# A fused encoder kernel: the attention weight chunks of units 1 to 3 are multiplied ten gathered rows apart, q and k first, v last

## Chip, core and metric

The kernel runs on one NeuronCore of a Trainium2 chip. TensorE (PE) multiplies matrices, VectorE (DVE), ScalarE (ACT) and GpSimd (POOL) do the elementwise work, SyncE (SP) issues the loads of weights, and GpSimd issues the gathers. The metric is the device time of one execution, in microseconds. Units of time below are microseconds unless marked ns.

## The reference

A trunk of two layers over 256 tokens of width 1024, all in float32. Cut to what matters:

```python
for l in range(DEPTH):                       # 2
    cols = rms_norm(x, norm_mix[l]) @ w_in[l]
    y_a = diff_attention(cols[:, :1536], ...)    # q, k, v: 512 columns each
    y_b = s5_mixer(cols[:, 1536:1792], ...)      # complex state space, scan, GLU
    y_c = rwkv7_mixer(cols[:, 1792:], ...)       # delta-rule state, chunked
    x = x + concat(y_a, y_b, y_c) @ w_out[l]
    x = x + peer_ffn(rms_norm(x, norm_ffn[l]), ...)

def peer_ffn(h):                             # per token: 8 heads x top 16 of 128*128 experts
    act = gelu(dot(u_tab[expert], h))        # 128 rows of u, 4 KB each
    return sum((gate * act) * v_tab[expert]) # 128 rows of v, 4 KB each
```

The rows of `u_tab` and `v_tab` are picked per token: 256 tokens x 256 rows x 4 KB x 2 layers is 537 MB, most of what the kernel moves.

## The kernel before, in words

A **unit** is one layer of one tile of 128 tokens; there are four, 0 to 3. A unit consists of mixing (the three branches and `w_out`), of PEER's product-key search, and of its **gather**: 256 indirect DMAs, each of one slot for all 128 tokens (128 x 4 KB = 512 KB), called rows here, numbered 0 to 255 in a unit. The first 20 rows are u rows, then u and v alternate. VectorE takes the dot product of every u row with the token (L2036, one instruction of 128x1024); TensorE adds up most v rows with diagonal weights (L2740 and L2743, into PSUM), VectorE a few.

Rows land in `arena`, a **ring of 16 slots**. GpSimd issues row g (L671) once the engine that used row g-16 is done with it. GpSimd does nothing else in these stretches.

While the rows of unit n-1 are gathered, the mixing and the search of unit n are woven in between. Every engine runs a generator of unit n's steps that stops at named points (`yield "da0"`), and a table `ROWS_BY` gives each name a row of the gather of unit n-1: the steps of that name run on that engine just before the work of that row. "Unit 1" below means the mixing of unit 1, woven into the rows of unit 0's gather (in the trace some 150 to 540), unit 2 into unit 1's, unit 3 into unit 2's. So the order of each engine is fixed in the program.

Weights come in **chunks** of 1 MB (one per unit is 0.5 MB) through `wring`, a ring of three slots, loaded by SyncE (L568) in the order of `RPLAN`: bc0 to bc4 (S5 and RWKV columns), da0 to da5 (attention columns, two chunks each for v, q and k), `probs` (no load: the softmax's probabilities live in that slot), out0 to out3 (`w_out`), then PEER's query weights. A chunk's load is issued when the chunk three places before it has been multiplied on TensorE. So the load of da0 waits for bc2, that of da3 for da0, that of out0 for da4, that of out1 for da5, and that of out2 for the attention that reads `probs`.

TensorE multiplies an attention chunk in `to_rows` (L2133, eight matmul records in the trace). `da0, da1` are v, `da2, da3` q, `da4, da5` k in units 1 to 3. Before, the rows of da0 to da5 lie 3 to 5 apart, together behind bc4 by some 20 rows. `s5_input`, `lora`, `s5_output`, `s5_glu` and `s5_sum` are TensorE's steps of the other branches between them; `values` on ScalarE copies v out of PSUM.

Of the kernel before, what the change touches and what calls it, by code (L numbers as in the profile page):

```python
# [49 lines left out]
BC_NAMES = ("bc0", "bc1", "bc2", "bc3", "bc4")  # L50
DA_NAMES = ("da0", "da1", "da2", "da3", "da4", "da5")
# [18 lines left out]
PLAN = []  # L70
for _n in range(UNITS):
    PLAN += [(_n, name) for name in BC_NAMES + DA_NAMES + ("probs",) + OUT_NAMES]
    if _n == 0:
        PLAN += [(_n, "q0"), (_n, "keys")] + [(_n, name) for name in Q_NAMES[1:]]
        continue
    if _n % TILES == 0:
        PLAN.append((_n, "keys"))
    PLAN += [(_n, name) for name in Q_NAMES]
# [15 lines left out]
for _s in range(SLOTS - LEAD):  # L94
# [25 lines left out]
        "glud": 103, "gss": 104, "abkr": 108, "mats": 108, "masked": 119, "p1": 123, "c1": 125, "u1":  # L120
        133, "d1": 133, "p2": 135, "c2": 137, "u2": 137, "d2": 137, "p3": 139, "c3": 142, "u3": 146,
        "d3": 146, "p4": 155, "c4": 155, "u4": 155, "d4": 156, "p5": 156, "c5": 157, "u5": 160, "d5":
        160, "rhs": 161, "rhsd": 162, "st": 162, "sta": 163, "sz": 163, "szd": 164, "oss": 165, "sa":
        165, "saa": 166, "y": 170, "yd": 172, "mean": 175, "dev": 180, "var": 181, "vara": 185,
# [4 lines left out]
    {  # L129
        "exp0": 0, "gate0": 5, "square": 7, "scale": 8, "turn": 8, "turned": 22, "late_t3a": 30,  # L130
# [4 lines left out]
        "tanh": 103, "glud": 106, "gss": 108, "abkr": 111, "mats": 113, "masked": 121, "p1": 124,  # L135
# [3 lines left out]
        "oss": 158, "sa": 159, "saa": 160, "y": 165, "yd": 169, "mean": 169, "dev": 170, "var": 170,  # L139
# [5 lines left out]
    {  # L145
# [5 lines left out]
        "glud": 84, "gss": 85, "abkr": 87, "mats": 89, "masked": 98, "p1": 101, "c1": 101, "u1": 105,  # L151
        "d1": 106, "p2": 108, "c2": 108, "u2": 112, "d2": 116, "p3": 120, "c3": 125, "u3": 130, "d3":
        130, "p4": 130, "c4": 133, "u4": 133, "d4": 133, "p5": 133, "c5": 134, "u5": 137, "d5": 138,
        "rhs": 140, "rhsd": 141, "st": 142, "sta": 143, "sz": 144, "szd": 146, "oss": 148, "sa": 150,
        "saa": 151, "y": 157, "yd": 157, "mean": 160, "dev": 160, "var": 160, "vara": 160, "outd":
# [7 lines left out]
        "exp4": 145, "gate4": 156},  # L163
# [51 lines left out]
def build_program(nc, A, out):  # L215
    ctx = ExitStack()
    with ctx:
# [127 lines left out]
        def quad(i):  # L345
            return bank[i][:, :].rearrange("p (a t) -> p a t", t=P)
# [18 lines left out]
        def s5_in(n, hf):  # L365

            return (quad(6), quad(7)) if n == 0 else ((quad(0), quad(1)), (quad(2), quad(5)))[hf]
# [6 lines left out]
        def kk_bank(n):  # L374

            return 3 if n else 7

        def v_bank(n):

            return 3 if n else 5  # L380
# [297 lines left out]
        def _(act):  # L678
# [64 lines left out]
            def mixing(n, layer, t):  # L743
# [55 lines left out]
                def turned_q():  # L799

                    act.wait_ge(qkT_ps, 2 * n + 1)
                    A_(qT[:, :, :], quad(qkb[0]), ACT.Copy).then_inc(qT_ok, 1)
                    act.wait_ge(qT_ok, n + 1)
# [50 lines left out]
                def values():  # L854

                    chunk_used(act, n, "da1" if n else "da5")
                    A_(v_tok[:, t, :], bank[v_bank(n)][:, :], ACT.Copy).then_inc(v_ok, 1)
                    act.wait_ge(v_ok, n + 1)
# [188 lines left out]
                yield "da2"  # L1047
                lora_inputs()
                values()
                yield "da5"  # L1050
# [11 lines left out]
                turned_q()  # L1062
                yield "abkr"
# [131 lines left out]
        def _(dve):  # L1195
# [130 lines left out]
            def mixing(n, layer, t):  # L1326
# [442 lines left out]
                def beside_rows():  # L1769
# [10 lines left out]
                    yield "da0"  # L1780
                    s5_turn(0)
                    yield "da1"
                    token_shift()
                    yield "da2"
                    s5_turn(1)
                    yield "da3"
# [3 lines left out]
                    yield "da4"  # L1790
                    s5_scan(1)
                    yield "da5"
# [282 lines left out]
        def _(pe):  # L2075
# [72 lines left out]
            def mixing(n, layer, t):  # L2148
# [393 lines left out]
                to_eight(n, "bc4", 2)  # L2542
                yield "bu"
                if n == TILES:
                    pe.wait_ge(tables_ok, 5)
                pe.wait_ge(raw_ok, 3 * n + 1)
                s5_input(0)
                yield "da0"
                pe.wait_ge(raw_ok, 3 * n + 3)
                s5_input(1)  # L2550
                to_rows(n, "da0", v_bank(n))
                yield "da1"
                to_rows(n, "da1", v_bank(n))
                yield "da2"
                pe.wait_ge(z_ok, 2 * n + 1)
                to_rows(n, "da2", qkb[0])
                yield "da3"
                to_rows(n, "da3", qkb[0])
                yield "da4"
                pe.wait_ge(z_ok, 2 * n + 2)  # L2560
                pe.wait_ge(v_ok, n + 1)
                lora()
                to_rows(n, "da4", qkb[1])
                yield "da5"
                to_rows(n, "da5", qkb[1])
                yield "sy"
                pe.wait_ge(raw_ok, 3 * n + 3)
                s5_output()
                yield "glu"
                s5_glu()  # L2570
                yield "tanh"
                pe.wait_ge(lora_ok, n + 1)
                spread("kk")
                qk_turns()
                yield "gss"
# [208 lines left out]
```

## Time and profile before

| | |
|---|---|
| Median of three runs | 1682.13 us (1680.4 to 1685.87) |
| Span of the profiled execution | 1679.1 us |
| Busy: PE / DVE / POOL / ACT | 1333.9 / 1342.8 / 1137.7 / 406.2 us |
| Moved by DMA | 639.62 MB, mean 381 GB/s |

The page gives no time of the profiled execution besides its span; the span lies 3.0 us below the median. No engine is busy for the whole span: stretches with different limits follow each other four times, once for every gather, so that the stretches have to be read one by one. In the stretches, a window's DMA share of about 1.03 and some 405 to 409 GB/s is the most that any shows; less than that is a dip. The idle time of an engine is told with what ended it.

### The profile page before, as it was taken

The page shows a single profiled execution, that of the slowest core. Times are in us where ns is not written, and L with a number is a line of the kernel's source. Part 1 is how long each engine was busy: PE and PEld are TensorE (multiplying, and loading weights), DVE is VectorE, ACT ScalarE, POOL GpSimd, SP SyncE. Part 2 cuts the span into 40 slices and gives each one's busy share as a digit, 9 for nine tenths or more (in the row PEclk, how much of TensorE's full clock was granted, in tenths as well). Part 3 has the DMA queues.
Part 4 walks back from the last instruction along what each step waited for, and adds up shares of the span by engine and source line. Part 5 has one row for each costly group of instructions (what it writes and reads, how often), then busy time and mean ns, then how long its engine had stood idle before and what let it go on. Part 6 is the DMA issues. An engine that isn't in the chain of part 4 may idle for free. (4 is left out here: it accounts for less than half of the span.)

```text
span 1679.1 us, 18073 instructions
## 1 busy us (share of the span) xinstructions
PE 1333.9 (79%) x5530; PEld 770.2 (46%) x5530; DVE 1342.8 (80%) x3353; ACT 406.2 (24%) x984; POOL 1137.7 (68%) x1043
## 2 busy tenths in 40 slices
PE   7997989689798499877987589977988937666658
PEld 6666644345464264445564264444445412222223
DVE  7859999986678899997758898996668888677663
ACT  5432123233112222333220231423121122001010
POOL 1005776777675767777767767778777777777773
PEclk9998999889998799898999889998999969988889
DMA  8389999999999999999999999999999999999997
GB/s 268 122 267 365 408 406 405 389 347 395 405 404 403 379 405 405 408 351 366 398 406 409 404 405 404 408 361 344 400 405 409 410 409 410 409 410 409 409 410 312
DMA packets 202147, 639.62 MB, mean 381 GB/s; under 512 B 22666, under 2 KB 39940, under 8 KB 202052
## 3 DMA queue, kind: packets, MB, share of 16 engines
q0 software_dynamic: 147728, 537.72, 81.9%
q1 hardware_dynamic: 49628, 99.92, 16.2%
q10 hardware_dynamic: 4696, 0.83, 0.2%
q8 instruction: 45, 0.74, 0.2%
q14 instruction: 50, 0.41, 0.1%
HBM read 637.35 MB, written 1.05 MB: 380 GB/s over the span
## 5 line engine op out<-in xcount | busy, mean ns | idle before, releaser
L671 POOL DMA_INDIRECT arena<-in_peer_u_dram,expert x512 | 566.4, 1106 | 299.4 <-issue 138.5
L671 POOL DMA_INDIRECT arena<-in_peer_v_dram,expert x512 | 563.6, 1101 | 201.6 <-issue 136.6
L2740 PE MATMUL bank<-arena,diag 128*128 128x512 f32 x768 | 443.0, 661 | 206.8 <-DMA arena<-in_peer_v_dram,expert 141.7
L2036 DVE SCALAR_TENSOR_TENSOR arena<-arena,normed 128x1024 f32<-128x1024 f32 x364 | 436.0, 1225 | 72.4 <-DMA arena<-in_peer_u_dram,expert 67.1
L2743 PE MATMUL bank<-arena,diag 128*128 128x512 f32 x768 | 423.3, 635 | 0.0
L2740 PEld LDWEIGHTS bank<-arena,diag 128*128 128x128 f32 x768 | 141.0, 206 | 400.5 <-issue 342.6
L2743 PEld LDWEIGHTS bank<-arena,diag 128*128 128x128 f32 x768 | 158.2, 206 | 207.1 <-issue 207.1
L2034 DVE SCALAR_TENSOR_TENSOR arena<-arena,bank 128x1024 f32<-128x1024 f32 x148 | 177.1, 1220 | 81.1 <-DMA arena<-in_peer_u_dram,expert 80.1
L1165 ACT ACTIVATE diag<-ident,weight 128x128 f32<-128x128 f32 x384 | 131.0, 392 | 235.7 <-DVE weight L2053 139.3
L2047 DVE SCALAR_TENSOR_TENSOR x<-arena,weight,x 128x1024 f32<-128x1024 f32 x96 | 123.4, 1285 | 21.5 <-DMA arena<-in_peer_v_dram,expert 20.0
L2117 PEld LDWEIGHTS bank<-h_cm,wring 128*128 128x128 f32 x768 | 92.3, 198 | 11.7 <-issue 6.6
L2117 PE MATMUL bank<-h_cm,wring 128*128 128x128 f32 x768 | 92.4, 281 | 4.3 <-DMA wring<-in_w_in_dram 4.3
L1169 ACT ACTIVATE dots<-dots 128x16 f32<-128x16 f32 x32 | 6.9, 216 | 340.0 <-DVE arena L2036 177.3
L2133 PE MATMUL bank<-wring,h_cm 128*128 128x512 f32 x192 | 88.0, 603 | 0.0
L2141 PE MATMUL bank<-wring,h_cm 128*128 128x512 f32 x128 | 58.2, 599 | 0.1
L2102 PE MATMUL bank<-h_cm,wring 128*128 128x128 f32 x384 | 48.1, 288 | 9.4 <-DMA wring<-in_peer_w_q_dram 4.5
L2133 PEld LDWEIGHTS bank<-wring,h_cm 128*128 128x128 f32 x192 | 36.2, 193 | 42.2 <-issue 41.7
L2102 PEld LDWEIGHTS bank<-h_cm,wring 128*128 128x128 f32 x384 | 47.3, 204 | 13.3 <-issue 8.4
L2043 DVE SCALAR_TENSOR_TENSOR bank<-arena,weight,bank 128x1024 f32<-128x1024 f32 x30 | 38.7, 1289 | 14.1 <-DMA arena<-in_peer_v_dram,expert 13.2
L1169 ACT ACT_TABLE_LOAD x24 | 30.8, 1283 | 70.0 <-DVE arena L2036 42.3
L1950 DVE SCALAR_TENSOR_TENSOR work<-work 128x64 f32<-128x64 f32 (+1 forms) x304 | 39.4, 204 | 0.7
L2141 PEld LDWEIGHTS bank<-wring,h_cm 128*128 128x128 f32 x128 | 23.6, 190 | 25.7 <-issue 25.5
(494 smaller groups left out, 1519.4 us busy)
## 6 DMA issues: line engine op xcount, KB each, us to landing
wring<-in_w_in_dram SPq DMA_DIRECT2D x40, 1024.0 KB, 11.6
wring<-in_peer_w_q_dram SPq DMA_DIRECT2D x25, 1024.0 KB, 12.9
wring<-in_w_out_dram SPq DMA_DIRECT2D x16, 1024.0 KB, 9.6
arena<-in_peer_u_dram,expert POOLq DMA_INDIRECT x512, 11.9
arena<-in_peer_v_dram,expert POOLq DMA_INDIRECT x512, 13.7
arena<-in_peer_w_q_dram SPq DMA_DIRECT2D x7, 1024.0 KB, 11.9
wring<-in_w_in_dram SPq DMA_DIRECT2D x4, 512.0 KB, 15.4
x<-in_x_dram SPq DMA_DIRECT2D x2, 512.0 KB, 7.4
```

The source lines that it names most:

```text
L671: nc.gpsimd.indirect_dma_start(out=rows[g % RING], out_offset=None, in_=tables[kind], in_offset=bass.IndirectOffsetOnAxis(ap=expert[:, n % ...
L1165: A_(diag[:, p % DIAGS, :], ident[:, :], ACT.Copy, scale=weight[:, slot:slot + 1]).then_inc(s_diag, 1)
L1950: last = stt(picks[c // 8][:, c % 8, :].rearrange("p (a b) -> p a b", b=TOPK), places, float(c), ids, ALU.is_equal, ALU.mult)
L2034: ins = stt(row2, row2, 1.0, hb_psum[n], ALU.mult, ALU.mult, accum_out=dots[:, slot:slot + 1])
L2036: ins = stt(row, row, 1.0, hb, ALU.mult, ALU.mult, accum_out=dots[:, slot:slot + 1])
L2047: ins = stt(x[:, t, :], row, weight[:, slot:slot + 1], x[:, t, :], ALU.mult, ALU.add)
L2102: last = mm(bank[b0 + j][:, 0:P], w[:, k, P * j:P * j + P], source[:, 4 * part + k, :], start=part == 0 and k == 0, stop=part == 1 and k == 3)
L2117: last = mm(bank[b0 + j % 4][:, at:at + P], w[:, k, P * j:P * j + P], source[:, 2 * part + k, :], start=False, stop=part == 3 and k == 1 a ...
L2133: last = mm(bank[b0][:, :], h_cm[:, 4 * part + k, :], w[:, k, :], start=part == 0 and k == 0, stop=part == 1 and k == 3)
L2141: last = mm(bank[4 + half_][:, :], mixed[:, OUT_K[name] + k, :], w[:, k, 512 * half_:512 * half_ + 512], start=name == "out0" and k == 0, ...
L2740: half = mm(bank[6][:, :], d, row[:, 0:512], start=first, stop=end)
L2743: mm(bank[7][:, :], d, row[:, 512:1024], start=first, stop=end).then_inc(s_pe_used, 1)
```

## The change

It concerns units 1 to 3; unit 0 stays.

- The chunks are loaded and multiplied in the order da2, da3, da4, da5, da0, da1 (`PLAN`): q and k, then v. What each holds stays. So the load of da2 waits for bc2, that of da5 for da2, that of da0 for da3, that of da1 for da4, that of out0 for da0, that of out1 for da1.
- Their rows, and those of bc1 to bc4, change in `ROWS_BY`:

| unit | | bc0 | bc1 | bc2 | bc3 | bc4 | da2 | da3 | da4 | da5 | da0 | da1 |
|---|---|---|---|---|---|---|---|---|---|---|---|---|
| 1 | before | 17 | 31 | 41 | 41 | 46 | 73 | 76 | 79 | 82 | 67 | 70 |
| 1 | now | 17 | 24 | 31 | 38 | 44 | 51 | 61 | 70 | 78 | 90 | 102 |
| 2 | before | 32 | 38 | 38 | 45 | 46 | 72 | 76 | 80 | 85 | 66 | 69 |
| 2 | now | 22 | 26 | 30 | 34 | 40 | 47 | 56 | 65 | 75 | 93 | 104 |
| 3 | before | 12 | 14 | 14 | 14 | 19 | 52 | 56 | 60 | 64 | 46 | 49 |
| 3 | now | 12 | 14 | 16 | 19 | 22 | 32 | 41 | 50 | 58 | 70 | 81 |

- Steps of VectorE and ScalarE that stood under the names da0 to da5 get names of their own (`z0`, `shift`, `z1`, `kk`, `scan`, `back`; `la`, `lo`) at the rows where they stood; `raw` moves up by 2 to 6 rows (in unit 3 down by 2). ScalarE's `values` moves from the row of da2 to behind `turned_q` (rows 105, 107, 85).
- TensorE's waits follow: q's first chunk waits for the channel data (`raw_ok`), v's first chunk for `lora_ok`, since it takes the bank that `lora` used. Two bank assignments change (`s5_in`, `kk_bank`).

The diff, of the tables one line each way:

```diff
-    PLAN += [(_n, name) for name in BC_NAMES + DA_NAMES + ("probs",) + OUT_NAMES]
+    PLAN += [(_n, name) for name in BC_NAMES + (DA_NAMES[2:] + DA_NAMES[:2] if _n else DA_NAMES) + ("probs",) + OUT_NAMES]
...
-        59, "late_id4": 62, "exp4": 65, "gate4": 66, "da0": 67, "da1": 70, "da2": 73, "da3": 76,
+        "late_t4b": 56, "late_t4c": 59, "da3": 61, "late_id4": 62, "exp4": 65, "gate4": 66, "z0": 67,
...
-            return (quad(6), quad(7)) if n == 0 else ((quad(0), quad(1)), (quad(2), quad(5)))[hf]
+            return (quad(6), quad(7)) if n == 0 else ((quad(3), quad(4)), (quad(2), quad(5)))[hf]
...
-            return 3 if n else 7
+            return 5 if n else 7
...
-                yield "da2"
+                yield "la"
                 lora_inputs()
-                values()
-                yield "da5"
+                yield "lo"
                 lora()
...
                 turned_q()
+                yield "va"
+                values()
...
-                    yield "da0"
+                    yield "z0"
                     s5_turn(0)
...
+                yield "da2"
+                pe.wait_ge(raw_ok, 3 * n + 1)
+                to_rows(n, "da2", qkb[0])
                 yield "bu"
+                pe.wait_ge(raw_ok, 3 * n + 3)
+                s5_input(0)
+                yield "da3"
+                to_rows(n, "da3", qkb[0])
+                yield "bv"
+                s5_input(1)
+                yield "da4"
                 if n == TILES:
                     pe.wait_ge(tables_ok, 5)
-                pe.wait_ge(raw_ok, 3 * n + 1)
-                s5_input(0)
-                yield "da0"
-                pe.wait_ge(raw_ok, 3 * n + 3)
-                s5_input(1)
-                to_rows(n, "da0", v_bank(n))
-                yield "da1"
-                to_rows(n, "da1", v_bank(n))
-                yield "da2"
-                pe.wait_ge(z_ok, 2 * n + 1)
-                to_rows(n, "da2", qkb[0])
-                yield "da3"
-                to_rows(n, "da3", qkb[0])
-                yield "da4"
-                pe.wait_ge(z_ok, 2 * n + 2)
-                pe.wait_ge(v_ok, n + 1)
-                lora()
                 to_rows(n, "da4", qkb[1])
                 yield "da5"
                 to_rows(n, "da5", qkb[1])
+                yield "lp"
+                pe.wait_ge(z_ok, 2 * n + 2)
+                lora()
                 yield "sy"
-                pe.wait_ge(raw_ok, 3 * n + 3)
                 s5_output()
+                yield "da0"
+                pe.wait_ge(lora_ok, n + 1)
+                to_rows(n, "da0", v_bank(n))
                 yield "glu"
                 s5_glu()
                 yield "tanh"
-                pe.wait_ge(lora_ok, n + 1)
                 spread("kk")
                 qk_turns()
+                yield "da1"
+                to_rows(n, "da1", v_bank(n))
```

How this moves instructions: TensorE in unit 2, before, behind the second half of `s5_input` (`bank<-u,bT`); `bank<-wring,h_cm` is an attention chunk, `bank<-arena,diag` a v row:

```order
459 L2161 MATMUL bank<-u,bT 128x128 x8
460 L2133 MATMUL bank<-wring,h_cm 128x512 x4
461 L2740 MATMUL bank<-arena,diag 128x512
462 L2743 MATMUL bank<-arena,diag 128x512
463 L2133 MATMUL bank<-wring,h_cm 128x512 x4
464 L2740 MATMUL bank<-arena,diag 128x512
465 L2743 MATMUL bank<-arena,diag 128x512
466 L2740 MATMUL bank<-arena,diag 128x512
467 L2743 MATMUL bank<-arena,diag 128x512
468 L2133 MATMUL bank<-wring,h_cm 128x512 x4
```

and now, from bc4's multiplication (`bank<-h_cm,wring`) on:

```order
431 L2127 MATMUL bank<-h_cm,wring 128x128 x16
432 L2749 MATMUL bank<-arena,diag 128x512
433 L2752 MATMUL bank<-arena,diag 128x512
434 L2749 MATMUL bank<-arena,diag 128x512
435 L2752 MATMUL bank<-arena,diag 128x512
436 L2749 MATMUL bank<-arena,diag 128x512
437 L2752 MATMUL bank<-arena,diag 128x512
438 L2143 MATMUL bank<-wring,h_cm 128x512 x4
439 L2749 MATMUL bank<-arena,diag 128x512
440 L2752 MATMUL bank<-arena,diag 128x512
```

The first attention chunk stood behind both halves of `s5_input`, ten v rows behind bc4; now it stands three v rows behind bc4, ahead of both halves, and its multiplication is what releases the next load.

VectorE in unit 2: the doubling that builds the table of phases (`e_cos`, `e_sin`, seven steps of six instructions in unit 2 alone, spread over bc1 to bc4). Before, its first steps (`e_cos<-cs` on) stand behind a whole round of the search for the last heads of unit 1 (`tops`, `work`):

```order
668 L1910 TENSOR_TENSOR work<-tops 128x256 x2
669 L1913 CAST work<-work 128x64
670 L1919 MAX work<-work 128x8 x2
671 L1923 MAX_INDEX work<-work 128x8 x2
672 L1927 MATCH_REPLACE work<-work 128x256 x2
673 L1931 MAX work<-work 128x8 x2
674 L1935 MAX_INDEX work<-work 128x8 x2
675 L1937 TENSOR_SCALAR small_p<-work 128x2
676 L2036 SCALAR_TENSOR_TENSOR arena,dots<-arena,normed 128x1024
677 L1310 COPY e_cos<-cs 128x8
678 L1311 COPY e_sin<-sn 128x8
679 L1315 TENSOR_TENSOR tok<-e_cos 128x8
```

and now they stand ahead of that search, two dots behind the channel data `h_cm`:

```order
660 L1531 TENSOR_SCALAR h_cm<-bank,pcol 128x128 x4
661 L2046 SCALAR_TENSOR_TENSOR arena,dots<-arena,normed 128x1024 x2
662 L1320 COPY e_cos<-cs 128x8
663 L1321 COPY e_sin<-sn 128x8
664 L1325 TENSOR_TENSOR tok<-e_cos 128x8
665 L1326 TENSOR_TENSOR e_cos<-e_sin 128x8
666 L1328 TENSOR_TENSOR e_cos<-tok,e_cos 128x8
667 L1331 TENSOR_TENSOR tok<-e_cos,e_sin 128x8
668 L1332 TENSOR_TENSOR e_sin<-e_sin,e_cos 128x8
```

The instructions of the doubling have moved up by six dots; the order of VectorE in units 1 and 3, and that of GpSimd and SyncE (by kind and size), stay.

## Rows read from the trace of the kernel before

**Rows 1.** The page: the DMA queues of gathers (q0) and loads (q1): packets, MB, share.

```profile
q0 software_dynamic: 147728, 537.72, 81.9%
q1 hardware_dynamic: 49628, 99.92, 16.2%
```

**Rows 2.** The page: the dots on VectorE, and a weight chunk's DMA (KB, us to landing).

```profile
L2036 DVE SCALAR_TENSOR_TENSOR arena<-arena,normed 128x1024 f32<-128x1024 f32 x364 | 436.0, 1225 | 72.4 <-DMA arena<-in_peer_u_dram,expert 67.1
...
wring<-in_w_in_dram SPq DMA_DIRECT2D x40, 1024.0 KB, 11.6
```

**Rows 3.** Windows: us, busy time of each engine (instructions), PE clock, DMA share, GB/s.

```profile
180.00:286.00 106.00, 96.79 (x368) 53.65 (x370) 103.28 (x317) 24.41 (x70) 76.05 (x67) 0.96 1.03 405
300.00:396.00 96.00, 76.86 (x322) 45.20 (x323) 78.70 (x150) 29.17 (x66) 75.87 (x67) 0.88 0.98 370
580.00:640.00 60.00, 57.09 (x273) 38.16 (x272) 54.90 (x194) 14.57 (x33) 41.99 (x37) 0.97 1.03 405
640.00:675.00 35.00, 35.00 (x106) 17.19 (x105) 33.15 (x90) 6.27 (x18) 23.56 (x24) 1.00 1.03 404
1023.00:1069.00 46.00, 45.19 (x186) 22.39 (x187) 44.87 (x103) 9.87 (x34) 31.77 (x28) 1.00 1.03 404
```

**Rows 4.** Waits of POOL in 290:396 (us in total, times, longest).

```profile
POOL arena L671 <- issue: 22.3, 73, 0.3
```

**Rows 5.** Groups of POOL's instructions in 290:396 (busy us, mean ns, idle before): u rows.

```profile
L671 POOL DMA_INDIRECT arena<-in_peer_u_dram,expert x37 | 43.4, 1174 | 11.3 <-issue 11.3
```

**Rows 6.** Timeline of POOL: the last long ring wait of units 1, 2, 3.

```profile
285.47 1.74 POOL L671 DMA_INDIRECT arena<-in_peer_u_dram,expert  x1 [2.15 <-DVE arena L2036]
...
674.83 1.68 POOL L671 DMA_INDIRECT arena<-in_peer_u_dram,expert  x1 [0.79 <-DVE arena L2036]
...
1068.73 1.68 POOL L671 DMA_INDIRECT arena<-in_peer_u_dram,expert  x1 [0.91 <-DVE arena L2036]
```

**Rows 7.** Groups of VectorE's instructions in 180:286: the dots.

```profile
L2036 DVE SCALAR_TENSOR_TENSOR arena<-arena,normed 128x1024 f32<-128x1024 f32 x32 | 38.3, 1227 | 0.6
```

**Rows 8.** Timeline of VectorE: dots that waited for their row, [idle before <- releaser].

```profile
580.16 1.23 DVE L2036 SCALAR_TENSOR_TENSOR arena<-arena,normed 128x1024 f32<-128x1024 f32 x1 [2.37 <-DMA arena<-in_peer_u_dram,expert]
...
638.28 1.23 DVE L2036 SCALAR_TENSOR_TENSOR arena<-arena,normed 128x1024 f32<-128x1024 f32 x1 [1.33 <-DMA arena<-in_peer_u_dram,expert]
...
640.83 1.23 DVE L2036 SCALAR_TENSOR_TENSOR arena<-arena,normed 128x1024 f32<-128x1024 f32 x1 [1.32 <-DMA arena<-in_peer_u_dram,expert]
...
1014.59 1.23 DVE L2036 SCALAR_TENSOR_TENSOR arena<-arena,normed 128x1024 f32<-128x1024 f32 x1 [2.27 <-DMA arena<-in_peer_u_dram,expert]
...
1017.14 1.23 DVE L2036 SCALAR_TENSOR_TENSOR arena<-arena,normed 128x1024 f32<-128x1024 f32 x1 [1.32 <-DMA arena<-in_peer_u_dram,expert]
```

**Rows 9.** Timeline of SyncE: loads of weight chunks (start, first to last issue, count).

```profile
272.50 7.19 SPq L568 DMA_DIRECT2D wring<-in_w_out_dram  x2
...
591.38 70.60 SPq L568 DMA_DIRECT2D wring<-in_w_in_dram  x8
...
649.60 12.38 SPq L568 DMA_DIRECT2D wring<-in_w_in_dram  x3
...
976.41 64.28 SPq L568 DMA_DIRECT2D wring<-in_w_in_dram  x8
...
1028.31 12.38 SPq L568 DMA_DIRECT2D wring<-in_w_in_dram  x3
...
1056.31 7.19 SPq L568 DMA_DIRECT2D wring<-in_w_out_dram  x2
```

**Rows 10.** Timeline of TensorE: chunk, wait (unit 1); v rows 47 (unit 2), 31 (unit 3).

```profile
275.69 3.60 PE L2133 MATMUL bank<-wring,h_cm 128*128 128x512 f32 x8
...
284.08 3.37 PE L2172 MATMUL bank<-work,cT 128*32 128x128 f32 x64 [3.08 <-DVE carry L1374]
...
621.69 1.02 PE L2743 MATMUL bank<-arena,diag 128*128 128x512 f32 x2
...
1006.12 1.02 PE L2743 MATMUL bank<-arena,diag 128*128 128x512 f32 x2
```

More of the change, by code:

```diff
@@ L112 @@
     {
[7 rows of a table removed]
[L120 to L124, printed above, removed]
[4 rows of a table removed]
-    {
-        "exp0": 0, "gate0": 5, "square": 7, "scale": 8, "turn": 8, "turned": 22, "late_t3a": 30,
[4 rows of a table removed]
-        "tanh": 103, "glud": 106, "gss": 108, "abkr": 111, "mats": 113, "masked": 121, "p1": 124,
[3 rows of a table removed]
-        "oss": 158, "sa": 159, "saa": 160, "y": 165, "yd": 169, "mean": 169, "dev": 170, "var": 170,
[5 rows of a table removed]
-    {
[5 rows of a table removed]
[L151 to L155, printed above, removed]
[4 rows of a table removed]
[8 rows of a table added]
+        "tanh": 100, "da1": 102, "glud": 103, "gss": 104, "va": 105, "abkr": 108, "mats": 108,
[4 rows of a table added]
+        "mean": 175, "dev": 180, "var": 181, "vara": 185, "outd": 196, "out3": 196, "xm": 196,
[4 rows of a table added]
+    },
+    {
[6 rows of a table added]
+        "tanh": 103, "da1": 104, "glud": 106, "va": 107, "gss": 108, "abkr": 111, "mats": 113,
[4 rows of a table added]
+        "mean": 169, "dev": 170, "var": 170, "vara": 170, "outd": 170, "out3": 173, "xm": 175,
[4 rows of a table added]
+    },
+    {
+        "exp0": 0, "gate0": 0, "late_t3a": 0, "square": 7, "scale": 8, "turn": 8, "turned": 10,
[5 rows of a table added]
+        "tanh": 78, "da1": 81, "glud": 84, "gss": 85, "va": 85, "abkr": 87, "mats": 89, "masked": 98,
[4 rows of a table added]
+        "dev": 160, "var": 160, "vara": 160, "outd": 165, "out3": 165, "xm": 169, "fsq": 172,
[4 rows of a table added]
+    },
     {
@@ L162 @@
         "exp3": 69, "gate3": 80, "late_t4a": 92, "late_t4b": 93, "late_t4c": 113, "late_id4": 133,
-        "exp4": 145, "gate4": 156},
+        "exp4": 145, "gate4": 156,
+    },
 )
@@ L1779, in beside_rows @@
                                 phase_doubling(layer, k)
-                    yield "da0"
+                    yield "z0"
                     s5_turn(0)
-                    yield "da1"
+                    yield "shift"
                     token_shift()
-                    yield "da2"
+                    yield "z1"
                     s5_turn(1)
-                    yield "da3"
+                    yield "kk"
                     lora_inputs()
@@ L1789, in beside_rows @@
                     s5_scan(0)
-                    yield "da4"
+                    yield "scan"
                     s5_scan(1)
-                    yield "da5"
+                    yield "back"
                     s5_back_re()
@@ L2542, in mixing @@
                 to_eight(n, "bc4", 2)
+                yield "da2"
+                pe.wait_ge(raw_ok, 3 * n + 1)
+                to_rows(n, "da2", qkb[0])
                 yield "bu"
+                pe.wait_ge(raw_ok, 3 * n + 3)
[5 more added lines that the diff above has]
+                yield "da4"
                 if n == TILES:
                     pe.wait_ge(tables_ok, 5)
-                pe.wait_ge(raw_ok, 3 * n + 1)
-                s5_input(0)
-                yield "da0"
-                pe.wait_ge(raw_ok, 3 * n + 3)
-                s5_input(1)
-                to_rows(n, "da0", v_bank(n))
-                yield "da1"
-                to_rows(n, "da1", v_bank(n))
-                yield "da2"
-                pe.wait_ge(z_ok, 2 * n + 1)
-                to_rows(n, "da2", qkb[0])
-                yield "da3"
-                to_rows(n, "da3", qkb[0])
-                yield "da4"
-                pe.wait_ge(z_ok, 2 * n + 2)
-                pe.wait_ge(v_ok, n + 1)
-                lora()
                 to_rows(n, "da4", qkb[1])
```

73 rows, old and new, of the table ROWS_BY are left out of this document.

## The prediction

> **What bounds the kernel now.** I read the windows first, stage by stage, since the page's shares average over stages. Two kinds of stretch follow each other in each of units 1 to 3 [rows 3]. In 180:286 (unit 1), 580:640 and 640:675 (unit 2) and 1023:1069 (unit 3) the DMA share is 1.03 at 404 to 405 GB/s, the most that a window beside weight loads shows; VectorE is busy 103.3 of 106, 54.9 of 60, 33.2 of 35 and 44.9 of 46 us there, and TensorE nearly as much. In 300:396 DMA falls to 370 GB/s and VectorE to 78.7 of 96: no engine and no transfer looks full.
>
> Next I asked what GpSimd waits for, as it issues the rows. In 290:396 the one entry is its own issue, 73 times 0.3 us [rows 4]. There one u row takes it 1174 ns [rows 5], with the 0.3 us some 1.47 us a row, while DMA at 405 GB/s needs 524,288 B / 405 GB/s = 1.29 us. So the dip is GpSimd's own pace and waits for nobody. The change of regime is sharp: the last long ring waits of units 1, 2, 3 end at 285.47, 674.83 and 1068.73, all released by a dot [rows 6]: up to there the ring is full and a slot comes free only when VectorE is done. I call these points the **anchors**. Behind an anchor the rest of the unit runs at a pace that neither loads nor TensorE set. What the change is worth is therefore how much earlier or later VectorE reaches each anchor.
>
> Last I asked what holds VectorE before an anchor. In unit 1 it is its own work: 32 dots with 0.6 us of idle ahead of them all [rows 7]. In unit 2 it stood idle for rows that hadn't landed: 2.37 us at 580.16, then 1.33 and 1.32 at 638.28 and 640.83; in unit 3 2.27 at 1014.59 and 1.32 at 1017.14 [rows 8]. At these points DMA sets VectorE's time, and there alone a load more or less counts.
>
> **The change, part by part.** No byte, matmul, dot or gather is added or taken away; everything is a question of when.
>
> *One load more.* A megabyte is 1,048,576 B / 405 GB/s = 2.59 us of all DMA engines [rows 3]. A load takes 11.6 us to land, since it shares with rows [rows 2].
>
> Unit 2, before: eight loads start from 591.38 on, and the last three of them from 649.60 on, so five ahead of the starved rows 60 to 64, the last of them used from 640.83 on [rows 8, 9]. The sixth is released when da0 (row 66) has been multiplied. Now the sixth is released by da2, at row 47. TensorE did row 47 from about 621 to 622.7 [rows 10], with bc0 to bc4 behind it as they will be now; with da2's 3.60 us in front of that row I put the new sixth at 625 (an estimate). With 11.6 us it lands at 637, ahead of the rows that VectorE waits for at 638.28 and 640.83. These rows land 2.59 us later, and VectorE waits that much longer: **+2.6**. Bounds: if VectorE reaches these rows later for another reason, the wait is swallowed (0); if the seventh (released by da3, nine rows on) also cuts in, +5.2.
>
> Unit 3, before: from 976.41 on, five ahead of 1017.14 and the sixth at 1028.31 [rows 9], released at row 46. Now it is released by da2 at row 32. TensorE was done with row 31 at 1007.1 [rows 10]; with da2's 3.60 us the load leaves at about 1011 (an estimate). By 1017.14 the load is 6.1 / 11.6 = 53% through: **+1.4**, bounds 0 and 2.6.
>
> Unit 1: the extra load (da2 at row 51) falls into a stretch where rows lie ready when VectorE comes [rows 7]: **0**, bounds 0 and 2.6 (all the cover gone).
>
> What the Trainium skill, "DMA: Bandwidth & Descriptors", section "Queues, rings and completion order", says on sharing is that each DMA engine takes turns between its queues, one packet at a time. The page's queues have 537.72 MB in 147,728 packets and 99.92 MB in 49,628 [rows 1], 3640 and 2013 B a packet, so by that rule a load gets 36% of the bytes whenever both queues have work: in unit 3's 6.1 us 0.36 x 6.1 x 405 = 0.89 MB, 2.2 us in place of 1.4, and the sum would be 0.8 us higher. The load's 11.6 us speak for a rate somewhat lower than that, since 1.05 MB would then land in 7.2 us.
>
> *The loads moved later.* out0 and out1 are now released by da0 and da1 (rows 90, 102 in unit 1). Before, they left at 272.50 and 7.19 us on, in unit 3 at 1056.31 [rows 9], around the anchor; now they leave some 15 to 20 us later, in the dip. There DMA has room (370 against 405 GB/s over 96 us is 3.4 MB) and GpSimd sets the pace: they cost **0**. They also give nothing back, except ahead of the anchor, where VectorE and not DMA is full. Their users (behind attention, row 175) are some 70 rows away.
>
> *TensorE's chunks.* One is 3.60 us [rows 10]. Four move up to 25 rows earlier, v's two go behind `s5_output` and behind `qk_turns`. Before an anchor TensorE is relieved of two chunks (7.2 us), which pays nothing as long as VectorE is full. Behind it v's chunks lie where TensorE waited for VectorE, 3.08 us for one input [rows 10]; of the 3.60 at most 0.5 us shows, on an engine 80% busy [rows 3]: **0**, and without that cover up to 3.6 us for one chunk. The new wait of da0 for `lora_ok` has v rows queued behind it; ScalarE's `lora` stands 8 rows earlier, so it is met. ScalarE's `values` comes later, at rows 105 to 107; behind it waits only the inner products' step at row 108: 0.
>
> *The doubling on VectorE in unit 2* moves ahead of the search, six dots up, to where VectorE stood idle 2.37 us [rows 8]. It fills that idle, so VectorE frees ring slots earlier, GpSimd issues rows 60 to 64 earlier, and VectorE comes to them earlier. But DMA is full from 580 to 640 [rows 3]: a row issued earlier queues longer and lands behind the same bytes, so the time is waited there instead: **0**, at best -2.4.
>
> *Sum:* 0 + 2.6 + 1.4 = +4.0 us, ends -2.4 and +2.6 + 5.2 + 2.6 = +10.4. The profiled span of 1679.1 becomes 1683.1; it lies 3.0 under the median, and I carry that: 1682.1 + 4.0 = **1686.1**. 0.3% is 5.0 us, about what a measurement of this kernel can tell from no change: 1677.1 to 1687.2.
>
> **The rivals.**
>
> A, *DMA before the anchors is the bound* (faster). For it: DMA share 1.03 in every such window. Against: VectorE at 92 to 98% there, and dots with 0.6 us of idle [rows 7]. If DMA decides, bytes moved behind an anchor are time: of out0 and out1 in units 1 and 3 one and a half each land before the anchor (272.50 and some 279 with 11.6 us to landing, against 285.47), in unit 2 none: 3 x 2.59 = 7.8 us, 1674.3. With -2.4 from the doubling, 1671.9.
>
> B, *the early loads cost everywhere* (slower). Loads now come evenly from bc0 on, and VectorE, having lost its cover of landed rows, waits in all three units: 2.6 + 5.2 + 2.6 = 10.4 us, 1692.5. It decides once the rows of unit 1 land less than 2.6 us ahead of their dots between rows 51 and 70. For it: VectorE did starve in units 2 and 3 with the loads bunched [rows 8]. Against: up to the anchor as many attention chunks are loaded as before.
>
> C, *nothing shows*: VectorE's full stretch absorbs the waits, since the loads that came at rows 66 to 85 are gone and it catches up: 1682.1. Against: VectorE has under 2 us of idle in 640:675 [rows 3] with which to catch up.
>
> That the chunks aren't spread can't be: TensorE's order is fixed in the program.
>
> **How the numbers follow.** Forecast 0.43, of it 0.10 above 1687.2; C 0.10; A 0.25; B 0.22. Faster by over 0.3%: A, 0.25. Slower: B and that 0.10, 0.32. Within: 0.43. Likeliest is the forecast, 1686.1. The range takes in A's 1671.9 and B's 1692.5: 1672 to 1693; the forecast's own is 1680 to 1690.
>
> **What would show it.** Right: in unit 2 VectorE's waits at rows 62 and 64 grow from 2.65 us to some 5, in unit 3 those at rows 40 and 42 from 3.6 to 5; the 2.37 us at row 28 go; GpSimd's waits behind the anchors are still its own issue, and GB/s there rise by two loads without more rows; the anchors lie 0, 2 to 3 and 4 us later. Wrong: dots in unit 1 that wait for rows (B), anchors earlier by 3 us or more (A), or VectorE waiting behind an anchor for TensorE's v chunks. If GpSimd's mean for a row changes in the dips, what it meets there is another cause that the sum leaves out.

## The result and the profile after

The changed kernel takes 1687.85 us (median of 15 runs, 1684.33 to 1692.15), the kernel before 1682.13 in the same comparison: a ratio of 1.0033, 95% interval 1.0022 to 1.0044, so 3.7 to 7.4 us slower. A second comparison of the same two kernels, made with the last experiments, gave 1684.25 against 1681.47, 1.0023 (1.0008 to 1.0037). The forecast was 1686.1 us. The profiled execution has a span of 1683.6 us (1679.1 before).

The page after, the DMA total. Nothing was added or taken away: the packets and bytes are those of before, and so are the counts of instructions (5530 matmuls, 3353 on VectorE).

```profile
DMA packets 202147, 639.62 MB, mean 380 GB/s; under 512 B 22666, under 2 KB 39940, under 8 KB 202052
```

Windows of the kernel after (columns as in [rows 3]; the last line is the kernel before, for the window above it):

```profile
180.00:286.00 106.00, 88.40 (x368) 47.89 (x367) 103.29 (x316) 24.20 (x69) 76.38 (x66) 0.95 1.03 405
580.00:640.00 60.00, 60.00 (x276) 37.83 (x275) 51.26 (x171) 16.57 (x38) 45.82 (x40) 1.00 1.03 401
...
300.00:396.00 96.00, 77.31 (x347) 46.89 (x346) 79.40 (x150) 31.14 (x70) 76.50 (x65) 0.91 0.98 372
...
1085.00:1170.00 85.00, 71.86 (x311) 42.22 (x310) 69.29 (x139) 26.68 (x63) 66.23 (x59) 0.94 1.00 381
...
1085.00:1170.00 85.00, 66.86 (x288) 39.16 (x287) 68.46 (x133) 23.65 (x57) 67.76 (x57) 0.92 0.96 360
```

Against [rows 3]: in unit 1 VectorE is as full as before (103.29 against 103.28 of 106) and TensorE is relieved by 8.4 us, which bought nothing. In 580:640 VectorE has lost 3.6 us of work (51.26 against 54.90) while DMA is as full as it was (share 1.03): VectorE waits, as the dots below show. In the dips (300:396 of unit 1, 1085:1170 of unit 3) DMA carries a little more, 372 and 381 GB/s against 370 and 360. In the first of them the loads brought 1.24 MB and the gathers 1.04 MB less, 65 rows in place of 67.

The dots of VectorE that waited in unit 2 (rows 54 to 64), and in unit 3 (rows 40 and 42; timeline after; the counterpart of [rows 8]):

```profile
628.65 1.23 DVE L2046 SCALAR_TENSOR_TENSOR arena<-arena,normed 128x1024 f32<-128x1024 f32 x1 [0.62 <-DMA arena<-in_peer_u_dram,expert]
632.56 1.23 DVE L2046 SCALAR_TENSOR_TENSOR arena<-arena,normed 128x1024 f32<-128x1024 f32 x1 [2.68 <-DMA arena<-in_peer_u_dram,expert]
636.50 1.23 DVE L2046 SCALAR_TENSOR_TENSOR arena<-arena,normed 128x1024 f32<-128x1024 f32 x1 [2.70 <-DMA arena<-in_peer_u_dram,expert]
639.05 1.23 DVE L2046 SCALAR_TENSOR_TENSOR arena<-arena,normed 128x1024 f32<-128x1024 f32 x1 [1.32 <-DMA arena<-in_peer_u_dram,expert]
641.62 1.23 DVE L2046 SCALAR_TENSOR_TENSOR arena<-arena,normed 128x1024 f32<-128x1024 f32 x1 [1.33 <-DMA arena<-in_peer_u_dram,expert]
645.10 1.23 DVE L2046 SCALAR_TENSOR_TENSOR arena<-arena,normed 128x1024 f32<-128x1024 f32 x1 [2.25 <-DMA arena<-in_peer_u_dram,expert]
...
1018.36 1.23 DVE L2046 SCALAR_TENSOR_TENSOR arena<-arena,normed 128x1024 f32<-128x1024 f32 x1 [1.44 <-DMA arena<-in_peer_u_dram,expert]
1022.44 1.23 DVE L2046 SCALAR_TENSOR_TENSOR arena<-arena,normed 128x1024 f32<-128x1024 f32 x1 [2.85 <-DMA arena<-in_peer_u_dram,expert]
```

The six waits of unit 2 add up to 10.9 us; the wait of 2.37 us at row 28 is gone. The loads that matter left SyncE here (timeline after):

```profile
624.62 0.37 SPq L577 DMA_DIRECT2D wring<-in_w_in_dram  x1
...
638.43 0.37 SPq L577 DMA_DIRECT2D wring<-in_w_in_dram  x1
...
1013.40 0.37 SPq L577 DMA_DIRECT2D wring<-in_w_in_dram  x1
```

They are the sixth and seventh load of unit 2 and the sixth of unit 3, which before left only from 649.60 and at 1028.31 [rows 9]. And the last long ring waits of GpSimd, the anchors [rows 6]:

```profile
283.36 1.74 POOL L680 DMA_INDIRECT arena<-in_peer_u_dram,expert  x1 [2.15 <-DVE arena L2046]
...
679.06 1.68 POOL L680 DMA_INDIRECT arena<-in_peer_u_dram,expert  x1 [0.79 <-DVE arena L2046]
...
1073.81 1.68 POOL L680 DMA_INDIRECT arena<-in_peer_u_dram,expert  x1 [0.91 <-DVE arena L2046]
```

The first gather began 2.2 us earlier in this execution (129.9 against 132.1 on GpSimd's timeline), ahead of anything that was changed; in all fourteen profiles of this study it began between 128.1 and 133.5. So the 4.5 us between the two profiled spans hide 6.7 us behind the first gather. From the start of its own gather, unit 1's anchor came at +0.1 us, unit 2's at +5.5, unit 3's at +1.4.

### The profile page after: what moved, and what is told of

It reads as the page before. It is cut to its first block and busy times, and to the rows that moved or that the text cites. A ratio compares the mean times of both kernels' runs of the same rounds, so it can differ in the third digit from the quotient of the medians.

```text
span 1683.6 us, 18068 instructions
## 1 busy us (share of the span) xinstructions
PE 1324.9 (79%) x5530; PEld 763.9 (45%) x5530; DVE 1344.6 (80%) x3353; ACT 406.0 (24%) x984; POOL 1133.8 (67%) x1043
## 3 DMA queue, kind: packets, MB, share of 16 engines
HBM read 637.35 MB, written 1.05 MB: 379 GB/s over the span
## 5 line engine op out<-in xcount | busy, mean ns | idle before, releaser
L680 POOL DMA_INDIRECT arena<-in_peer_v_dram,expert x512 | 556.9, 1088 | 210.5 <-issue 137.7
L2749 PE MATMUL bank<-arena,diag 128*128 128x512 f32 x768 | 437.6, 653 | 219.0 <-DMA arena<-in_peer_v_dram,expert 153.5
L2752 PE MATMUL bank<-arena,diag 128*128 128x512 f32 x768 | 419.0, 629 | 0.0
L2749 PEld LDWEIGHTS bank<-arena,diag 128*128 128x128 f32 x768 | 137.5, 203 | 413.2 <-issue 344.9
L2752 PEld LDWEIGHTS bank<-arena,diag 128*128 128x128 f32 x768 | 155.9, 203 | 203.4 <-issue 203.4
L2127 PEld LDWEIGHTS bank<-h_cm,wring 128*128 128x128 f32 x768 | 93.8, 200 | 12.0 <-issue 7.2
## 6 DMA issues: line engine op xcount, KB each, us to landing
wring<-in_w_in_dram SPq DMA_DIRECT2D x40, 1024.0 KB, 11.6
```

The lines of the kernel that those rows point to most:

```text
L680: nc.gpsimd.indirect_dma_start(out=rows[g % RING], out_offset=None, in_=tables[kind], in_offset=bass.IndirectOffsetOnAxis(ap=expert[:, n % ...
L2127: last = mm(bank[b0 + j % 4][:, at:at + P], w[:, k, P * j:P * j + P], source[:, 2 * part + k, :], start=False, stop=part == 3 and k == 1 a ...
L2749: half = mm(bank[6][:, :], d, row[:, 0:512], start=first, stop=end)
L2752: mm(bank[7][:, :], d, row[:, 512:1024], start=first, stop=end).then_inc(s_pe_used, 1)
```

## The experiments

Three theories were set against each other. **Theory 1**, the prediction's: a load more lands ahead of the rows that VectorE is starved of. **Theory 2**: what costs is VectorE's new order in unit 2, the doubling ahead of the search, which goes with a ring wait of 8.7 us on GpSimd ahead of row 82, where the first profile of the kernel before has 2.4. **Theory 3**: the late v chunks and the out loads behind the anchor cost.

In the experiments a load is held back by a wait on SyncE, ahead of the load's issue, until a given row of the gather has been used; no other engine's order changes. (A load of a later chunk stands behind it in SyncE's program and can be held with it.)

```diff
+HOLD = {(2, "da5"): 62, (3, "da5"): 42}
...
+                if (n, name) in HOLD:
+                    row_used(sp, ROWS * (n - 1) + HOLD[n, name])
                 load(n, name)
```

**One load held in units 2 and 3.** The edit above, in the changed kernel.

> The changed kernel; only the issue of one load a unit is held back: da5's in unit 2 until row 62, in unit 3 until row 42 has been used. The order of every engine stays. Theory 1 (bytes ahead of starved rows): the sixth load no longer lands ahead of the rows that VectorE waits for, so unit 2 gives back 2.6 to 4.3 us and unit 3 1.4: 1682 to 1684 us, 3 to 5.5 us under the changed kernel's 1687.85. Theory 2 (VectorE's order in unit 2, the doubling ahead of the search): the loss stays, 1687 to 1688.

Measured: 1679.89 us, 0.9984 of the kernel before (0.9971 to 0.9998). VectorE's waits in 600:685 (us in total, times, longest) fell from 10.9 to 7.4 us:

```profile
DVE arena L2049 <- DMA arena<-in_peer_u_dram,expert: 7.4, 6, 1.3
```

On SyncE's timeline the held load of unit 2 leaves together with da0's:

```profile
642.92 0.92 SPq L578 DMA_DIRECT2D wring<-in_w_in_dram  x2
```

From the start of the gather, da5's load left 14.8 us later than in the changed kernel (108.6 against 93.8), da0's 1.0 later. The whole loss is gone, and the time lies 2 us under the range that was expected. The total alone doesn't prove the cause, since holding loads makes the kernel before faster too (below). The rows do: row 64, the last starved one, was used 109.9 us behind the start of its gather, against 114.3 in the changed kernel and 108.7 and 112.8 in two profiles of the kernel before, and the anchor of unit 2 stands 33.9 to 34.0 us behind that row in all four. So what moved the anchor of unit 2 lies ahead of row 64, and it went when one load left later, with the order of TensorE and VectorE unchanged. In unit 3 the same holds for row 42: 84.9 us here against 87.3 in the changed kernel and 85.6 and 85.4 before, and 51.3 to 51.6 us from there to the anchor. Theories 2 and 3 don't explain that.

Nor does the loss lie behind the anchors. From each anchor to the start of the next gather, units 1 to 3 together took 763.9 and 761.7 us in the kernel before, 763.5 and 765.1 in the changed kernel, 764.0 here.

**The doubling back at its old rows.** `"bc1"` to `"bc4"` of VectorE's doubling get names of their own, at rows 38, 38, 45, 46 in unit 2 (the lines that enter them in the table are left out here):

```diff
-                    for name, ks in (("bc1", range(4)), ("bc2", (4,)), ("bc3", (5,)), ("bc4", (6,))):
+                    for name, ks in (("pd1", range(4)), ("pd2", (4,)), ("pd3", (5,)), ("pd4", (6,))):
```

> The changed kernel with VectorE's doubling in unit 2 back at its old rows (38, 38, 45, 46); all loads and TensorE's chunks stay. Theory 1: row 64 lands behind the same bytes, the waits only change place: within 1 us of 1687.85. Theory 2: 3 to 5 us of the loss come back, 1683 to 1685.

Measured: 1688.05 us, 1.0044 (1.0028 to 1.006). Theory 2 falls. The waits only changed place, as expected: 7.6 us in 560:600 and 3.4 in 600:685, 11.0 in all, against none and 10.9 (waits of VectorE in these two windows of this kernel).

```profile
DVE arena L2049 <- DMA arena<-in_peer_u_dram,expert: 7.6, 3, 4.8
...
DVE arena L2049 <- DMA arena<-in_peer_u_dram,expert: 3.4, 2, 2.5
```

**Fewer bytes in the same loads.** The loads of da5 and da0 of unit 2 bring a quarter; the other three quarters are left out:

```diff
+                    if (n, name) in ((2, 'da5'), (2, 'da0')):
+                        dst, src = dst[:, 0:1, :], src[:, 0:1, :]
```

> The changed kernel; the loads of da5 and da0 in unit 2 bring a quarter of their megabyte (the rest of the two chunks is left out, so q, k, v of unit 2 are computed with stale weights). Measures the price of the bytes: theory 1: three quarters of 2.59 us for da5's load, which lands wholly ahead of row 64, and of some 1.5 us for da0's, which is part of the way: 3 us less, about 1684.8, all of it before unit 2's last long ring wait. Theory 2: 1687 to 1688.

Measured: 1682.58 us, 1.0005 (0.9993 to 1.0018): 5 us under the changed kernel in its first comparison, 3 us by the ratio of its second. The anchor of unit 2 stands 145.8 us behind the start of the gather against 148.2, 2.4 us less. Against the second comparison the intervals overlap, and the stage is one profile; both point to a price in the bytes, near the 3 us that were expected.

**The order alone.** q and k first, v last, but the rows of the old burst; TensorE's steps are put back so that both halves of `s5_input` stand ahead of da2 (left out here):

```diff
+_OLD = ({"bc1": 31, "bc2": 41, "bc3": 41, "bc4": 46, "raw": 50, "da2": 67, "da3": 70, "da4": 73, "da5": 76},
+        {"bc0": 32, "bc1": 38, "bc2": 38, "bc3": 45, "bc4": 46, "raw": 50, "da2": 66, "da3": 69, "da4": 72, "da5": 76},
+        {"bc1": 14, "bc2": 14, "bc3": 14, "bc4": 19, "raw": 23, "bu": 26, "da2": 46, "da3": 49, "da4": 52, "da5": 56})
```

> One part alone: q and k first and v last as in the changed kernel, v's chunks late as there (rows 90 and 102 in unit 1), but bc1 to bc4 at their old rows and the four chunks of q and k at the old rows of the burst (67, 70, 73, 76; 66, 69, 72, 76; 46, 49, 52, 56). Theory 1 (a load more ahead of starved rows): the sixth load leaves where it left before, so nothing is lost: 1681 to 1683.5. Theory 3 (the v chunks and the out loads in the stretch behind the anchor cost): they are there as in the changed kernel, so the time stays at 1686 to 1688.

Measured: 1682.96 us, 1.0015 (1.0000 to 1.0029). By the time it is inside theory 1's range; by the interval a small cost of the order, up to 5 us, is not excluded. The span of its profile was 1678.2, row 64 was used 110.1 us behind the start of its gather, and the stretches behind the anchors took 761.9 us together. v's chunks and the out loads are as late here as in the changed kernel, so theory 3 as the cause of the whole loss falls with this and with the first experiment; as a part of it, it stays open.

**The kernel before, with two loads held.** `HOLD = {(2, "da1"): 58, (2, "da2"): 64, (3, "da1"): 40, (3, "da2"): 42}`.

> The kernel before; the loads of da1 and da2 are held back, in unit 2 until rows 58 and 64, in unit 3 until rows 40 and 42 have been used. Theory 1: two megabytes less lie ahead of the starved rows, so VectorE's waits there (2.65 us in unit 2, 3.6 us in unit 3) shrink or go: 3 to 6 us faster than before, 1676 to 1679, unless the held loads make TensorE late for da1. Theory 2: 1682, no change.

Measured: 1678.94 us, 0.9978 (0.9965 to 0.9991), within the range expected. Unit 3's anchor came 132.6 us behind the start of its gather against 137.2. In unit 2 VectorE waited for none of the rows 60 to 64, and the anchor came at 143.3 us; the stretch behind it took 260.0 us against 256.8 and 255.5 in the kernel before. My guess in the next expectation was TensorE late for the held chunks; the trace says otherwise. In 690:712 TensorE waited 6.9 us for v rows, and VectorE for the row of a dot, row 94 (timeline of this kernel):

```profile
700.87 1.23 DVE L2039 SCALAR_TENSOR_TENSOR arena<-arena,normed 128x1024 f32<-128x1024 f32 x1 [3.04 <-DMA arena<-in_peer_u_dram,expert]
```

The held loads left from 640.91 on, with those of da3 to da5 and of out0 and out1 close behind, up to 691.27; that these together starved the row thirty rows later is the likely reading, not tested by itself. In the kernel before VectorE doesn't wait for a row there.

**Unit 3 alone held, in the kernel before.** `HOLD = {(3, "da1"): 40, (3, "da2"): 42}`.

> The kernel before with da1's and da2's loads held in unit 3 alone, until rows 40 and 42 have been used. The profile with both units held had unit 3 4.3 us shorter and unit 2 3.8 us longer, where TensorE came late for the held chunks. Theory 1: unit 3's 4.3 us stay and unit 2's loss goes: 1677 to 1678.5. If the two units are not independent: 1679 to 1682.

Measured: 1679.52 us, 0.9996 (0.9982 to 1.0009). The expectation missed. Unit 3's anchor came at 132.9, so the 4.3 us were there, but unit 2, whose code is that of the kernel before, took 5.1 us more to its anchor (147.8 against 142.7 in that kernel's first profile). So a single execution of unit 2 isn't a fixed length.

**Two loads held, in the changed kernel.** Either in both units, `HOLD = {(2, "da4"): 58, (2, "da5"): 64, (3, "da4"): 40, (3, "da5"): 42}`, or two in unit 3 only.

> The changed kernel with two loads a unit held back, da4's and da5's, in unit 2 until rows 58 and 64, in unit 3 until rows 40 and 42 have been used. Theory 1: another megabyte leaves the way of the starved rows, 2 to 2.6 us in unit 2 and 2 to 3.5 us in unit 3 below the kernel with da5 held (1679.9): 1674 to 1677. If TensorE comes to da4 in unit 2 (row 65) before the load, some of that goes again: 1677 to 1680.

> As with one load held in unit 2 (da5 until row 62), two in unit 3 (da4 and da5 until rows 40 and 42). Theory 1: unit 3 gains 2 to 3.5 us over one load held, 1676.5 to 1678. If bytes are not it: 1680.

Measured: 1674.57 us, 0.9958 (0.9942 to 0.9974), and 1677.96, 0.9977 (0.9963 to 0.9991). Both as theory 1 has it. The first is the fastest kernel of this study, 7 us under the kernel before. Its waits of VectorE in 600:685:

```profile
DVE arena L2049 <- DMA arena<-in_peer_u_dram,expert: 4.2, 3, 2.2
```

On its timeline the held loads of unit 2 leave at 634.19 (da4) and together at 642.11 (da5 and da0). In 690:712 VectorE has no wait for a row, unlike in the kernel before with two loads held: with the chunks spread, out0 left only at 699.39, with the burst at 684.45.

**Which unit, and how steady.** The changed kernel with da5 held in unit 2 alone, in unit 3 alone, the changed kernel again beside them, and the kernel before profiled again.

> The changed kernel with da5's load held back in unit 2 alone, until row 62 has been used. With both units held the time was 1679.9 us, 8 us under the changed kernel. Theory 1, with the stages of one profile each (unit 2 lost 4.9 us, unit 3 0.9): unit 2's share is the larger, 1682 to 1683.5. If the units lose alike: 1684.

> The changed kernel with da5's load held back in unit 3 alone, until row 42 has been used. Theory 1: 1.4 us from the load, up to 2.1 by the profile with both held: 1685.5 to 1686.5. If the units lose alike: 1684.

> The changed kernel unaltered, timed beside the two others on the same chip, and profiled a second time. Expected 1687 to 1688; in the profile rows 64 of unit 2 land 114 to 115 us behind the start of their gather, as in the first (114.2). If a single profile is no measure of unit 2, that figure moves by several us.

> The kernel before unaltered, profiled a second time: in the first profile row 64 of unit 2 landed 108.7 us behind the start of its gather, in the profile of a kernel whose unit 2 is the same 113.8. If 108.7 is the rule: 108 to 110; if unit 2 has two courses: some 114.

Measured: 1682.63 us, 1.0001 (0.9988 to 1.0014); 1682.22, 1.0002 (0.9987 to 1.0017); the changed kernel 1684.25, 1.0023 (1.0008 to 1.0037); the kernel before, one run, 1682.52. Unit 2 alone came as expected, unit 3 alone 3 us under its range, and the changed kernel 3 us under its own; all three had been reckoned from 1687.85. Each unit's held load gives some 3.5 us back (1.0023 less 1.0001 and 1.0002), both together 6.6 (1.0023 less 0.9984, across two comparisons); their shares can't be told apart by these intervals, so the larger share that I gave unit 2 isn't shown by the times. The row that the last two expectations named, 64, was used 114.7 us behind the start of its gather in the changed kernel, as in its first profile (114.3), and 112.8 in the kernel before, between the two values that were set against each other there. So the second profile of the kernel before shows that unit 2 of unchanged code has more than one course. VectorE's waits for rows in 560:690 were 6.5 us in the first profile; in the second they are (us in total, times, longest):

```profile
DVE arena L2036 <- DMA arena<-in_peer_u_dram,expert: 8.8, 7, 1.9
```

The same view of the changed kernel's second profile; its first had 10.9:

```profile
DVE arena L2046 <- DMA arena<-in_peer_u_dram,expert: 11.9, 6, 2.9
```

Over all profiles that fit one of these lines, from the first instruction of the gather into which a unit is woven to the unit's anchor, on GpSimd's timeline (the second line takes in the kernel with the doubling back and, for unit 3, the one with fewer bytes in unit 2; a unit without a held load is counted with its kernel):

| loads ahead of the starved rows | unit 2, us | unit 3, us |
|---|---|---|
| as before | 142.7, 146.8, 147.8; order alone 144.0 | 137.2, 136.8; order alone 137.1 |
| as in the changed kernel | 148.2, 148.7, 149.6, 147.6 | 138.6, 139.1, 139.7, 139.1, 137.4 |
| changed, da5 held | 143.9, 144.2, 144.6 | 136.5, 137.1 |
| changed, da4 and da5 held | 140.6 | 134.3, 134.3 |
| before, da1 and da2 held | 143.3 | 132.6, 132.9 |

The means of the first two lines are 145.3 and 148.5 in unit 2, 137.0 and 138.8 in unit 3: the changed kernel lost 3.2 and 1.8 us there. The third line's, 144.2 and 136.8, lie 4.3 and 2.0 us under the second.

## Why the prediction was right, point by point

- **What bounds the kernel, and the anchors.** Right. GpSimd's waits behind the anchors are almost all its own issue as before: 70 times 0.3 us in 680:790 against 70 in 676:787.
- **Unit 1, 0.** Right: the anchor moved 0.1 us, and VectorE waited for no row there.
- **Unit 2, +2.6.** The mechanism is shown: the sixth load left at 624.62 (625 was estimated) and the rows landed later; held back, the time returned. The sign that was named came only in part: the waits at rows 62 and 64 grew from 2.65 to 3.6 us (4.4 in the second profile), not to 5, and the rest was waited for at rows 54 to 60, to which VectorE, with the doubling done before, now came earlier. On size the first pair of profiles says +5.5 and would have told that the bound of +5.2 was nearer, since the seventh load at 638.43 had 6.7 us ahead of the last starved dot at 645.10. That load, 6.7 of 11.6 us through, adds 1.5 us by the prediction's own reckoning, 4.1 in all. The means over several profiles say +3.2. The true one isn't settled more closely: the kernel before varies by 5 us in this unit.
- **Unit 3, +1.4.** Right in place: the load left at 1013.40 (1011 was estimated), and by the means it cost 1.8. The waits at rows 40 and 42 grew from 3.6 to 4.3 us, 5.6 in the second profile; 5 was named. The prediction ended the load's time at 1017.14, where row 42 was used before; the row itself came later, at 1022.44, so 9.0 of 11.6 us of the load lay ahead of it, which gives 2.0 in place of 1.4.
- **The loads moved later, 0.** Right in units 2 and 3: the stretch behind the anchor took 256.8 and 255.5 us in unit 2 before and 256.1 and 256.6 after, in unit 3 260.5 and 259.6 before and 259.9 and 260.2 after. In unit 1 it took 246.6 and 246.7 before, 247.5 and 248.3 after, and GpSimd's mean for a row from the anchor to row 175 was 1175 and 1192 ns before, 1202 and 1197 after: the sign that the prediction named for a cause left out of its sum. Over all profiles this stretch took 245.0 to 248.3 us, so that a cost of one to two us there is neither shown nor excluded. DMA's rate rose by about two loads only in 1085:1170; in 300:396 the load's bytes came with fewer rows. Besides, "they also give nothing back" may be too short: in the kernel before with two loads held VectorE waited behind the starved rows, in the changed kernel with two loads held it didn't. That the spread is worth time there isn't clear of the noise: 1674.57 against 1678.94 us, 0.9958 (0.9942 to 0.9974) against 0.9978 (0.9965 to 0.9991), in two comparisons.
- **TensorE's chunks, 0.** v's chunks ran at 288.90 and 301.71 in unit 1, 3.60 us each, and the anchor of unit 1 didn't move for it. That the order alone costs nothing at all isn't shown (1.0015, 1.0000 to 1.0029).
- **The doubling, 0.** Right, and for the reason given: the wait at row 28 went, and rows 54 to 64 were waited for instead.
- **The sum.** +4.0 was forecast; +5.7 by the medians (3.7 to 7.4 by the interval) in the first comparison, and +2.8 by the medians, 3.9 by the ratio of 1.0023, in the second. The two terms together were 5.0 by the means of the stages, 1.0 more than forecast. With a unit 2 that varies by 5 us, how close 1686.1 came is partly luck; that the loss lies ahead of the anchors of units 2 and 3, and not of unit 1, is not. The forecast called it "within 0.3%" as the likeliest and slower with 0.32; the first comparison puts it just above that bound, the second below.
- **The rivals.** A (DMA ahead of the anchors as the bound, so that loads moved behind them are time) went the wrong way as a forecast of the change, but bytes taken from ahead of an anchor did become time, in units 2 and 3 where VectorE starved. B (waits in all three units) fell: unit 1 kept its cover. C fell: VectorE didn't catch up.
- **The sharing of DMA.** The Trainium skill, "DMA: Bandwidth & Descriptors", section "Queues, rings and completion order", has the engines take turns between queues, a packet at a time; from the packets' sizes I had 36% for a load and, from the 11.6 us to landing, a lower share of 22% (1.05 MB of 405 GB/s times 11.6 us). While one load was alone on its queue the trace after gives 1.05 of 3.21 MB in 628:636, 33%, and 0.90 of 2.76 MB in 1018.1:1025, 33%. So the rule, with the profile's packets taken for its packets, is nearer than the 22%; each is an estimate. With it unit 3's term would have been 2.2; the means show 1.8, midway between that and the 1.4, so the size of the term doesn't decide between them.

The queues in 628:636 of the kernel after, packets, MB, share of 16 engines (q0 the gathers, q1 the load):

```profile
q0 software_dynamic: 594, 2.16, 68.8%
q1 hardware_dynamic: 528, 1.05, 34.4%
```

## What to carry to other kernels

Where a transfer of weights and a stream of gathers share full DMA engines, the issue time of a load is a decision of its own: here a load that left as soon as its slot was free cost about its bytes at the one place where an engine starved (3.2 and 1.8 us, against 2.59 for a megabyte). Spreading the uses of weights spreads their loads forward, too; look for the starved rows first and hold the loads behind them. Spread alone cost here (1.0033 and 1.0023), spread and hold together paid (0.9958), hold alone paid too (0.9978); that it paid less isn't clear of the noise.

## What wasn't expected of the hardware

The same code took 142.7, 146.8 and 147.8 us from the start of unit 1's gather to unit 2's anchor in three profiled executions, while unit 1's stretch, where VectorE is full, stayed within 153.3 to 153.8 us over all fourteen. The stretch in which VectorE starves for rows varied from run to run by as much as the change was worth. The stretch behind unit 1's anchor, at GpSimd's pace, spread over 3 us as well (245.0 to 248.3 over all fourteen). One pair of profiles is no measure of such a stretch.
